# Square root of a linear recurrence formed as exp of half the logarithm, in an 8-core decoder layer

### What does this kernel compute?

```python
def rg_lru(x, pos, h0, wa, ba, wx, bx, lam):
    ...
    gate_a = jax.nn.sigmoid(jnp.einsum('blhi,hij->blhj', xb, wa).reshape(b, l, RG_WIDTH) + ba)
    gate_x = jax.nn.sigmoid(jnp.einsum('blhi,hij->blhj', xb, wx).reshape(b, l, RG_WIDTH) + bx)
    log_a = -RG_C * gate_a * jax.nn.softplus(-lam.astype(jnp.float32))
    reset = (pos == 0)[None, :, None]
    a = jnp.where(reset, 0.0, jnp.exp(log_a))
    mult = jnp.where(reset, 1.0, jnp.sqrt(-jnp.expm1(2.0 * log_a)))
    u = xf * gate_x * mult
    ...  # h[t] = a[t] * h[t-1] + u[t]

def layer(x, pos, rg_h0, rg_buf, ssd_h0, ssd_buf, p):
    x = x + 0.5 * rmsnorm(swiglu(rmsnorm(x, ...), ...), ...)
    mix, new = mixer(rmsnorm(x, p['n_mix_pre']), ...)
    x = x + rmsnorm(mix, p['n_mix_post'])
    x = x + 0.5 * rmsnorm(swiglu(rmsnorm(x, ...), ...), ...)
    return x, new
```

### What does the change do?

The clamp's upper bound becomes the largest float below one, so that the logarithm's argument stays above zero. The one square root on ScalarE becomes a logarithm and, after a wait for it, an exponential of half of it, in the same place of ScalarE's order and on the same buffer.

```diff
+BELOW_ONE = 1.0 - 2.0 ** -24
...
         def root(v):
             t, g = UNITS[v]
             a.wait_ge(*PLd.at("mu1", v))
-            a.activation(out=RM[:, 0:t.T], in_=RM[:, 0:t.T], func=AF.Sqrt, scale=-0.25, bias=0.25).then_inc(*ACTd.up(("mu", v)))
+            a.activation(out=RM[:, 0:t.T], in_=RM[:, 0:t.T], func=AF.Ln, scale=-0.25, bias=0.25).then_inc(*ACTd.up())
+            a.wait_ge(*ACTd.now())
+            a.activation(out=RM[:, 0:t.T], in_=RM[:, 0:t.T], func=AF.Exp, scale=0.5).then_inc(*ACTd.up(("mu", v)))
...
         def clamp(v):
             T_ = UNITS[v][0].T
             g.wait_ge(*PLd.at("sqa", v))
-            g.tensor_scalar(out=RM[:, 0:T_], in0=RM[:, 0:T_], scalar1=1.0, scalar2=0.0, op0=ALU.min, op1=ALU.max).then_inc(*PLd.up(("mu1", v)))
+            g.tensor_scalar(out=RM[:, 0:T_], in0=RM[:, 0:T_], scalar1=BELOW_ONE, scalar2=0.0, op0=ALU.min, op1=ALU.max).then_inc(*PLd.up(("mu1", v)))
```

### What did one profiled run look like?

How to read it: one execution, slowest core, us unless ns; L and a number is a source line. 1 busy time by engine, 2 the same in 40 slices (tenths; PEclk the granted TensorE clock), 3 DMA queues, 4 the chain that set the end, 5 groups by cost and what they waited for, 6 DMA issues and landing times.

```text
span 2738.2 us, 49139 instructions; the slowest of 8 cores (2714.9 to 2738.2 us)
## 1 busy us (share of the span) xinstructions
PE 2272.9 (83%) x14522; PEld 1206.9 (44%) x14522; DVE 1418.4 (52%) x2255; ACT 1289.1 (47%) x2378; POOL 848.8 (31%) x1493
## 2 busy tenths in 40 slices
PE   5779996995777799988998799967758659999998
PEld 3334443443444455544554455443336534444444
DVE  1122322224888888777888787774355412232312
ACT  2122322123777787767777687765534322222211
POOL 5211212013755455543454354442222200000100
PEclk9989998997999899989999999988865569999999
DMA  9965655458996455455434433336469970121201
GB/s 178 174 96 94 108 77 99 68 108 125 146 164 158 90 143 140 108 142 177 119 114 148 149 120 124 108 140 233 168 195 273 315 264 16 62 70 35 93 1 54
DMA packets 278048, 355.61 MB, mean 130 GB/s; under 512 B 124678, under 2 KB 220942, under 8 KB 271212
## 3 DMA queue, kind: packets, MB, share of 16 engines
q1 hardware_dynamic: 121132, 287.90, 31.4%
q0 software_dynamic: 156656, 64.56, 21.9%
HBM read 365.66 MB, written 98.04 MB: 169 GB/s over the span
## 4 chain that ended last, share of the span: by engine, by line
PE 48%; DVE 17%; issue 11%; DMA 9%; ACT 9%; POOL 4%; SPq 1%; DVEq 1%; ACTq 0%; another core or an unknown queue 0%; POOLq 0%
PE bank L464 10%; PE bank L467 9%; PE bank L492 7%; PE bank L512 5%; DVE arena L1456 4%; DVE arena L1503 2%; PE bank L659 2%; DMA arena<-xp 2%; DMA arena<-wd 2%; PE bank L687 2%; DMA arena<-mscr 2%; PE bank L669 2%; ACT arena L1136 1%; PE bank L677 1%; PE bank L528 1%
## 5 line engine op out<-in xcount | busy, mean ns | idle before, releaser
L1456 DVE SCALAR_TENSOR_TENSOR arena<-arena 128x512 f32<-128x512 f32 (+1 forms) x600 | 451.6, 753 | 93.0 <-ACT arena L1036 25.0
L512 PE MATMUL bank<-arena 128*128 128x512 bf16 (+1 forms) x1920 | 410.4, 363 | 52.5 <-DVE arena L1588 18.7
L1427 DVE TENSOR_TENSOR arena<-arena,bank 128x512 bf16<-128x512 f32 x176 | 121.0, 688 | 529.3 <-PE bank L467 507.2
L464 PE MATMUL bank<-arena 128*128 128x512 bf16 x1408 | 342.7, 387 | 35.0 <-DVE arena L1427 8.9
L492 PE MATMUL bank<-arena 128*128 128x512 bf16 (+1 forms) x1496 | 335.4, 383 | 20.2 <-DMA arena<-wd 20.2
L467 PE MATMUL bank<-arena 128*128 128x512 bf16 x1408 | 339.6, 385 | 0.0
L974 ACT ACTIVATE arena<-bank 128x512 f32<-128x512 f32 x176 | 104.6, 597 | 482.8 <-PE bank L464 481.9
L512 PEld LDWEIGHTS bank<-arena 128*128 128x128 bf16 x1920 | 165.6, 102 | 233.0 <-issue 97.8
L492 PEld LDWEIGHTS bank<-arena 128*128 128x128 bf16 (+1 forms) x1496 | 146.0, 99 | 194.7 <-issue 29.8
L464 PEld LDWEIGHTS bank<-arena 128*128 128x128 bf16 x1408 | 135.5, 99 | 198.1 <-issue 50.4
L1819 POOL TENSOR_SCALAR rs<-ss 128x1 f32<-128x1 f32 (+2 forms) x134 | 26.0, 194 | 625.4 <-ACT arena L916 439.2
(11 more groups left out here) (249 smaller groups left out, 3970.7 us busy)
## 6 DMA issues: line engine op xcount, KB each, us to landing
arena<-uscr SPq DMA_DIRECT2D x160, 512.0 KB, 5.5
arena<-mscr SPq DMA_DIRECT2D x40, 1280.0 KB, 7.9
arena<-x SPq DMA_DIRECT2D x46, 512.0 KB, 4.2
x<-arena SPq DMA_DIRECT2D x32, 512.0 KB, 6.1
arena<-sss SPq DMA_DIRECT2D x16, 1024.0 KB, 9.8
o_sss<-arena SPq DMA_DIRECT2D x16, 1024.0 KB, 7.8
arena<-xp SPq DMA_DIRECT2D x30, 512.0 KB, 4.9
uscr<-win POOLq DMA_DIRECT2D x48, 256.0 KB, 6.6
```

The source lines that it names most:

```text
L464: ins = pe.matmul(pg[:, :], F["WG"][j][:, k, o:o + 128], F["XNT"][:, k, :], start=k == 0, stop=k == 7)
L512: ins = pe.matmul(p[:, 0:t.T], slot[:, k * 256 + off:k * 256 + off + 128], X[:, k, 0:t.T], start=k == 0, stop=k == 7)
L1427: v.tensor_tensor(out=F["HT"][:, fc, :], in0=F["SG"][fc % 2], in1=BANK[2 * (fc % 2) + 1][:, :], op=ALU.mult).then_inc(*DVEd.up(("ht", ph, ...
L1456: v.scalar_tensor_tensor(out=xc[:, 0:T_], in0=wk[:, kk * sh:kk * sh + T_], scalar=PF[:, base + kk:base + kk + 1], in1=xc[:, 0:T_], op0=ALU ...
```

### What were the times without the change?

| | |
|---|---|
| median of 3 runs | 2747.6 us (2741.95 to 2949.98) |
| profiled execution | 2739.2 us, span 2738.2 us on the slowest core |
| spans of the 8 cores | 2714.9 to 2738.2 us |
| granted TensorE clock, mean | 0.911 to 0.923 of full speed |
| TensorE busy | 2272.9 us (83%) |
| VectorE busy | 1418.4 us (52%) |
| ScalarE busy | 1289.1 us (47%) |
| GpSimd busy | 848.8 us (31%) |
| chain that ended last | PE 48%; DVE 17%; issue 11%; DMA 9%; ACT 9%; POOL 4% |

### Did it help?

Run time stayed within half a per cent, up by 0.38%.

| | before | after |
|---|---|---|
| median of 20 runs each | 2749.6 us | 2762.7 us |
| ratio | | 1.0038, 95% interval 1.0020 to 1.0056 |
| profiled execution | 2739.2 us, span 2738.2 us | 2759.2 us, span 2758.1 us |
| end of the first root to end of the last, mean of 8 cores | 1291.1 us | 1301.8 us |
| ScalarE busy, slowest core | 1289.1 us | 1307.5 us |

The account below looks back on a forecast made before the run. The prediction saw the mixer's chain of waits pass between VectorE and TensorE, touching ScalarE only now and then. Of 26 us added on ScalarE some 9 pass: 2747.6 + 9, just under 2757; predicted 2756 us, between 2744 and 2774.

Parts of the forecast that it names:

- within 2%: Whole kernel: time changes by no more than 2% either way, chance 0.95.
- the first of two ways: Mixer: ScalarE's silus come later and TensorE, waiting for them 9.7 us in 14 waits of 25 units, passes the delay on.
- the place of the slack: Further on in the same unit, ScalarE's wait for TensorE ahead of its exponentials, up to 5.0 us, absorbs remaining delay.
- the second way: Behind the root: GpSimd, waiting 78.9 us in 29 waits, waits longer, but VectorE's scan doesn't show as waiting for its product.
- share a table: At the root on ScalarE: logarithm and exponential need a single table load ahead of the pair.
- the number of loads stays: ScalarE: the logarithm's table load replaces the square root's and the silu's load stays, so the count is unchanged.
- 26 us more work on ScalarE: ScalarE at the roots: 32 full units at 0.72 us make 23 us, eight narrow at about 0.35 us make 3.
- a third of the 26 us: Mixer: share of ScalarE's added time that reaches the kernel's end, some 9 us.
- The strong rival: ScalarE: exponential needs its own load, 40 of 1.283 us, 51 us more, kernel 2825 us; slower by over 2% given 0.04.

### Why the size of the prediction was right and its account incomplete

The prediction was 2756 us, 8 or 9 us more than before, and within 2%. The kernel became 0.38% slower, some 10 us. The direction and the first of two ways were foreseen; the place of the slack was wrong, and the second way was put at nothing.

**The main cause.** At each of the 32 full roots of the mixer ScalarE finishes 0.72 us later, as it does two instructions of 0.63 us, 0.09 us apart, where it did one (and some 0.35 us later at the 8 narrow ones). With the square root kept and an idle copy of the same width put ahead of it, the kernel took 1.0046 times the time before (1.0024 to 1.0068), against 1.0038 (1.0020 to 1.0056) for the change, and each of the four steps with one merge of an output chunk that were compared, where no output rows are worked on, grew by the same amount within 0.02 us (0.87 us in the mean). So it is the time in that place that costs, and not the functions. From there the delay goes two ways.

**The first way, named in the prediction: ScalarE's silus and TensorE's transposes.** In a step with one merge ScalarE has no idle time from the root to the silus. TensorE's transposes on core 0, before (root started at 1683.17 us) and after (logarithm started at 1696.94 us):

```profile
1689.10 0.61 PE L538 MATMUL bank<-idb,arena 128*128 128x128 bf16 x8 [0.89 <-ACT arena L1055]
```

```profile
1703.59 0.61 PE L539 MATMUL bank<-idb,arena 128*128 128x128 bf16 x8 [1.08 <-ACT arena L1056]
```

They start 5.93 and 6.65 us behind it: all of the 0.72 us arrives. With an idle copy of the same width behind the root, where the root's own result isn't late, steps with one merge grew by 0.77 us and the kernel took 1.0017 times the time (1.0000 to 1.0033). With the same copy some 5 us later, behind the silus, they grew by 0.02 us (1.0007, 0.9989 to 1.0025).

**The slack was looked for in the wrong place.** The prediction let ScalarE's wait for TensorE ahead of its exponentials, further on in the same unit, take up part of the delay. It didn't: in the step just shown that wait was 2.71 us before and 2.86 us after, since TensorE was late by then itself. What took it up was a wait right behind the root, in steps with two merges. ScalarE there, before and after:

```profile
1415.24 0.63 ACT L1121 ACTIVATE arena<-arena 128x512 f32<-128x512 f32 x1
1415.89 1.28 ACT L1180 ACT_TABLE_LOAD   x1
1417.18 1.09 ACT L1180 ACTIVATE arena<-bank 128x512 f32<-128x512 f32 x2
1419.29 0.60 ACT L1180 ACTIVATE arena<-bank 128x512 f32<-128x512 f32 x1 [1.02 <-PE bank L677]
```

```profile
1424.76 0.63 ACT L1122 ACTIVATE arena<-arena 128x512 f32<-128x512 f32 x1
1425.48 0.63 ACT L1124 ACTIVATE arena<-arena 128x512 f32<-128x512 f32 x1
1426.13 1.28 ACT L1183 ACT_TABLE_LOAD   x1
1427.42 1.09 ACT L1183 ACTIVATE arena<-bank 128x512 f32<-128x512 f32 x2
1428.81 0.60 ACT L1183 ACTIVATE arena<-bank 128x512 f32<-128x512 f32 x1 [0.30 <-PE bank L678]
```

The tanh of the second merge waited 1.02 us for TensorE's matmuls and now waits 0.30; the 0.72 us are gone, and the step stays at 40.9 us. It was so in all four such steps that were compared, on core 0: 0.99 to 1.03 us before, 0.27 to 0.30 after. With two copies behind the root, 1.4 us, the wait was gone and these steps too grew, by 0.48 us, and those with one merge by 1.42.

**The second way, missed: GpSimd's product runs into VectorE's multiply.** The prediction saw GpSimd wait longer for the root before it multiplies the input by it (the product), and put no cost on that, as VectorE's scan doesn't show up as waiting for the product. That reading of the waits holds, but the two engines also get in each other's way. VectorE's gate multiply and GpSimd's product of the kernel before, in the same step with one merge, core 0:

```profile
1685.37 0.45 DVE L1539 TENSOR_TENSOR arena<-arena 128x256 f32<-128x256 f32 x1 [0.17 <-DVE arena L1533]
```

```profile
1684.01 1.27 POOL L2035 TENSOR_TENSOR arena<-arena 128x512 f32<-128x512 f32 x1 [2.21 <-ACT arena L1121]
```

The product ends at 1685.28 us, 0.09 us ahead of the multiply. VectorE, then GpSimd, in the kernel after:

```profile
1698.57 0.42 DVE L1536 TENSOR_TENSOR arena<-bank,arena 128x256 f32<-128x256 f32 x1
1699.17 0.88 DVE L1542 TENSOR_TENSOR arena<-arena 128x256 f32<-128x256 f32 x1 [0.17 <-DVE arena L1536]
```

```profile
1698.50 1.27 POOL L2038 TENSOR_TENSOR arena<-arena 128x512 f32<-128x512 f32 x1 [2.93 <-DVE arena L1533]
```

Now the product lasts until 1699.77 us and the multiply takes 0.88 us; all that VectorE does behind it comes 0.47 us later. On TensorE the late silus weigh more here, and the step grew by 0.62 us. In the other three of the four steps one more VectorE instruction grew, the first of the three multiply-adds of a convolution that stand in one row, behind the gate multiply. The step from root 17 on, core 0, before and after:

```profile
1311.94 0.43 DVE L1539 TENSOR_TENSOR arena<-arena 128x256 f32<-128x256 f32 x1 [0.17 <-DVE arena L1533]
...
1312.81 2.91 DVE L1456 SCALAR_TENSOR_TENSOR arena<-arena 128x512 f32<-128x512 f32 x3
```

```profile
1319.53 0.92 DVE L1542 TENSOR_TENSOR arena<-arena 128x256 f32<-128x256 f32 x1 [0.17 <-DVE arena L1536]
...
1320.89 3.30 DVE L1459 SCALAR_TENSOR_TENSOR arena<-arena 128x512 f32<-128x512 f32 x3
```

The gate multiply took 0.49 us more and the three multiply-adds 0.39, so the scan came 0.88 us late, more than the 0.72 us of the silus; this step grew by 1.08 us in the median of the cores. With ScalarE alone made late neither grew in it, so both are GpSimd's doing; why the multiply-add takes longer was not taken apart.

Over all of the mixer some of the 128 gate multiplies were long already: 57 on core 0 took over 0.6 us before, and 73 after. That moved the median from 427 to 862 ns, while the mean went from about 0.71 to 0.78 us. The busy time went from 91.3 to 100.4 us in the mean of the cores; in the three kernels where ScalarE alone was made later it stayed at 91.4 or 91.5. With the product alone made late, by 0.64 us through a second clamp on GpSimd ahead of it, the multiply took 98.8 us and the kernel 1.0034 times the time (1.0018 to 1.0051).

**The sum.** The two instructions share a table, as forecast. The forecast that the number of loads stays missed by a little: 168 table loads on each core before, 165 after. The forecast of 26 us more work on ScalarE came out at 18 busy us, as three loads of 1.283 us went and the 40 gaps of 0.09 us count as idle (26 - 3.8 - 3.6 is 18.6). That a third of the 26 us would pass, 9 us, came close to the measured 10 by luck: the third was a guess, and it stood for steps that let all through or more, steps that let nothing through, and a slowdown of VectorE that it left out. Behind a term guessed as one share stood a cost that depends on the step. The strong rival, a load for the exponential and 2825 us, didn't come about. The Trainium skill, in "ScalarE: Activation LUTs", section "Table sets: the hidden batching unit", lists one set of tables that holds both exp and ln; the trace agrees, with no load at any of the 40 exponentials.

**What stays open.** The shares of the two ways in the total aren't resolved. The copy behind the root gave 1.0017 and the late product 1.0034, and their intervals overlap each other's and the change's. The four steps with one merge that were followed make 3.5 us of the change's 11.5 us from root to root. The first eight steps make 4.2 us, unevenly (from 1.8 us less to 2.0 us more in a step); they cost 4.6 us with the product alone late and nothing (-0.1 us) with the copy behind the root, which points to the second way, but no step of them was followed.

### What carries over to other kernels?

An added instruction costs by its place in an engine's fixed order: look at the next wait of that engine behind it, in each kind of step by itself, and ask whether it waits for something that the delay leaves alone. Here 0.7 us cost 0.77 us in each step of one kind at one place, nothing in steps of another kind, and 0.02 us at a place 5 us later. And where an engine comes late without anybody waiting for it, look at what it will then run beside: a result that nobody waits for can still cost, through the neighbour that its work slows down. Here that cost stood in no list of waits; it came out of durations compared line by line.

### What did the runs show of the hardware?

A VectorE multiply of two SBUF operands, 128x256 fp32, that takes 0.45 us with no GpSimd multiply beside it took 0.88 us when it started inside a GpSimd multiply of 1.27 us on SBUF, and ended 0.28 us behind it. VectorE instructions of the same size with one operand in PSUM (line 1536 after, started 0.07 us behind the same product) took their usual 0.42 us. This fits the Trainium skill, "SBUF — State Buffer", section "SBUF: two separate sides", by which a VectorE instruction with two SBUF inputs and a GpSimd instruction that reads SBUF hold a shared pair of ports one after the other, for a whole instruction each. The ends don't come out exactly so: if the multiply had been held until the product's end and had then taken its 0.42 to 0.45 us, it would have ended at 1700.19 us or later; it ended at 1700.05. The trace can't tell a multiply that is held from one that runs slower.
